# Recurrent stage of a hybrid decoder layer: three equal chunks, gate groups interleaved with the next tile, first convolution inside the last attention phase

**Profiler page.** The page is one execution under the profiler, slowest core; times in us unless marked ns, Lnnn a source line. Parts: engine busy times, 40 slices in busy tenths (PEclk is TensorE's granted clock), DMA queues, the critical chain, the costliest instruction groups (busy, mean ns, idle before and its releaser), DMA issues.

```text
span 2638.4 us, 32809 instructions; the slowest of 8 cores (2632.7 to 2638.4 us)
## 1 busy us (share of the span) xinstructions
PE 2367.8 (90%) x11341; PEld 1053.9 (40%) x11560; DVE 1295.8 (49%) x1686; ACT 909.1 (34%) x1517; POOL 164.0 (6%) x314
## 2 busy tenths in 40 slices
PE   1789998888879999999997999887999999999996
PEld 1433333333334444444444433333334444444443
DVE  5655555566573535511354545556777353111145
ACT  1225546554542012201240554565555301011033
POOL 0000000000000000011000000000000000100000
PEclk9899999889889999999998999988999999999998
DMA  8143332223236997674964433322343686654462
GB/s 215 42 91 67 61 63 50 45 52 67 50 60 145 222 218 160 134 128 80 223 208 112 79 58 68 60 43 51 64 72 65 147 215 159 113 103 78 79 211 112
DMA packets 92481, 281.77 MB, mean 107 GB/s; under 512 B 29056, under 2 KB 39424, under 8 KB 79504
## 3 DMA queue, kind: packets, MB, share of 16 engines
q0 software_dynamic: 44640, 159.40, 36.0%
q1 hardware_dynamic: 47680, 120.26, 13.6%
HBM read 390.74 MB, written 37.75 MB: 162 GB/s over the span
## 4 chain that ended last, share of the span: by engine, by line
PE 62%; DVE 17%; ACT 8%; issue 6%; DMA 5%; SPq 1%; DVEq 0%; ACTq 0%; POOL 0%; POOLq 0%
PE ps L424 61%; DVE s_all L412 9%; ACT s_all L398 7%; DMA s_all<-w_o 3%; DVE s_all L873 2%; DVE s_all L408 2%; DVE s_all L401 2%; SPq L533 1%; DMA s_all<-be_bc 1%; DVE s_all L475 1%; DVE s_all L415 1%; ACT L381 1%; DMA s_all<-s_all 1%; DVEq L202 0%; DMA s_all<-sin_t 0%
## 5 line engine op out<-in xcount | busy, mean ns | idle before, releaser
L424 PE MATMUL ps<-s_all 128*128 128x512 bf16 (+4 forms) x11069 | 2350.8, 379 | 188.0 <-ACT s_all L398 82.4
L424 PEld LDWEIGHTS ps<-s_all 128*128 128x128 bf16 (+3 forms) x11288 | 1037.1, 100 | 1496.3 <-issue 404.6
L398 ACT ACTIVATE s_all<-ps,s_all 128x512 f32<-128x512 f32 (+1 forms) x432 | 264.6, 641 | 1009.3 <-PE ps L424 858.0
L412 DVE SCALAR_TENSOR_TENSOR s_all<-s_all 128x1040 f32<-128x1040 f32 (+5 forms) x324 | 481.1, 1485 | 110.8 <-ACT s_all L398 73.0
L398 ACT ACTIVATE s_all<-s_all 128x512 f32<-128x512 f32 (+7 forms) x501 | 367.6, 737 | 423.2 <-DVE s_all L412 154.5
L412 DVE SCALAR_TENSOR_TENSOR s_all<-s_all,ps 128x512 f32<-128x512 f32 x128 | 87.5, 686 | 538.9 <-PE ps L424 538.1
L398 ACT ACTIVATE s_all<-ps 128x512 bf16<-128x512 f32 (+4 forms) x409 | 226.4, 622 | 277.5 <-PE ps L424 240.9
L401 DVE TENSOR_TENSOR s_all<-s_all 128x512 bf16<-128x512 f32 (+4 forms) x330 | 189.7, 584 | 224.4 <-ACT s_all L398 196.1
L412 DVE SCALAR_TENSOR_TENSOR s_all<-ps,s_all 128x512 f32<-128x512 f32 (+2 forms) x276 | 188.0, 723 | 89.5 <-DMA s_all<-r_s 45.2
L433 POOL DMA_DIRECT2D s_all<-w_in x196 | 103.5, 529 | 1837.5 <-PE ps L424 1812.0
L725 DVE TENSOR_TENSOR s_all<-s_all 128x1024 bf16<-128x1024 bf16 x124 | 85.4, 689 | 100.5 <-ACT s_all L398 100.5
(11 more groups left out here) (13 smaller groups left out, 115.5 us busy)
## 6 DMA issues: line engine op xcount, KB each, us to landing
s_all<-w_in POOLq DMA_DIRECT2D x196, 512.0 KB, 6.0
s_all<-x SPq DMA_DIRECT2D x32, 1024.0 KB, 8.6
s_all<-w_attn_out POOLq DMA_DIRECT2D x32, 512.0 KB, 6.7
s_all<-w_rnn_out POOLq DMA_DIRECT2D x32, 512.0 KB, 6.5
r_s<-s_all SPq DMA_DIRECT2D x16, 1024.0 KB, 5.1
s_all<-w_o POOLq DMA_DIRECT2D x32, 512.0 KB, 9.6
s_all<-r_s SPq DMA_DIRECT2D x16, 1024.0 KB, 6.6
out<-s_all SPq DMA_DIRECT2D x16, 1024.0 KB, 4.4
```

The source lines that it names most:

```text
L398: P.op("act", lambda e: e.activation(out=out, in_=in_, func=func, **kw), rd, wr)
L412: P.op("dve", lambda e: e.scalar_tensor_tensor(out=out, in0=a, scalar=s, in1=b, op0=op0, op1=op1), rd, [out])
L424: P.op("pe", lambda e: e.matmul(out, lhsT=lhsT, rhs=rhs, start=start, stop=stop), [lhsT, rhs], [out], signal=stop)
```

**Old kernel.**

| what | value |
|---|---|
| time, median of 3 runs | 2642.03 us (2641.49 to 2682.13) |
| time of the profiled execution, and its span | 2639.95 us, 2638.4 us |
| TensorE busy in the span | 2367.8 us (90%) |
| VectorE busy | 1295.8 us (49%) |
| ScalarE busy | 909.1 us (34%) |
| share of TensorE in the chain that ended last | 62% |
| share of VectorE and ScalarE in that chain | 17% and 8% |
| VectorE op on 128x1040 f32 (L412) | 1485 ns mean with 5 other forms |
| recurrent stage of pass 0, within 520 to 800 us | TensorE busy 234.74 us, granted clock 0.90 |
| recurrent stage of pass 1, within 1820 to 2080 us | TensorE busy 238.12 us, granted clock 0.96 |

**Reference program.**

```python
h = layer_norm(concat([meta, x]), ln_emb_g, ln_emb_b)      # (2064, 2048)
xr, gr, q, k, v, ga, mg = split(h @ w_in + b_in)           # w_in (2048, 12800)
# branch A: recurrent
c = causal_depthwise_conv(xr, conv_w, conv_b)              # width 4
gate_r, gate_i = sigmoid(blockdiag(c, w_ra) + b_ra), sigmoid(blockdiag(c, w_ri) + b_ri)   # 8 blocks of 256
log_a = 8 * gate_r * log_sigmoid(lam); a = exp(log_a)
u = sqrt(1 - a*a) * gate_i * c                             # the factor is 1 at position 0
h_t = a_t * h_{t-1} + u_t                                  # scan over positions
y_a = (h_t * silu(gr)) @ w_rnn_out
# branch B: rotary q and k, window of 128, meta tokens always seen, a sink per head
y_b = (attention(q, k, v) * silu(ga)) @ w_attn_out
mixed = sigmoid(mg_A) * y_a + sigmoid(mg_B) * y_b
out = layer_norm(alpha * h + mixed @ w_o + b_o)
```

**Change tried.** The 1040 columns of pass 0 are cut as 348, 346 and 346 for k, for `xr_tile` and for the gates, where they were 16, 512 and 512; pass 1 stays at two chunks of 512. `gates` takes a list of chunk projections and issues one after every third gate group; the list is the first tile of the next block (in the last block the first merge gate tile). Each tile's `decay` follows its own gate groups. The memset of the first column of `a2` is put behind the convolution that it stood ahead of. The projections and convolutions of tiles 0 and 1 are put behind the first of the four gate tiles of the last attention phase, and that phase's rate of attention items per chunk goes from 17/11 to 17/11.5.

```diff
-        chunks_m = ([(0, NMETA)] if ps == 0 else []) + chunks
+        chunks_m = [(0, 348), (348, 346), (694, 346)] if ps == 0 else chunks
...
-                        if n == NMETA:
-                            prs.append((KM[r0:r0 + 32, kh, half * 32:half * 32 + NMETA], src))
-                        else:
-                            prs.append((KT[r0:r0 + 32, kh, cs - OFF:cs - OFF + n], src))
+                        m = max(OFF - cs, 0)
+                        if m:
+                            prs.append((KM[r0:r0 + 32, kh, half * 32:half * 32 + NMETA], src[:, 0:m]))
+                        prs.append((KT[r0:r0 + 32, kh, cs + m - OFF:cs - OFF + n], src[:, m:n]))
...
-                if bi == 5:
-                    kt(0, NMETA)
-                    kt(*chunks[0])
+                if bi == 4:
+                    kt(*chunks_m[0])
...
+                if bi == 7:
+                    kt(*chunks_m[1])
...
-            kt(*chunks[1])
+            kt(*chunks_m[2])
...
-        rate[0] = 17.0 / 11.0
-        for j in range(4):
-            ga_tile(j, True)
-
-        def xr_tile(ft):
+        def xr_chunks(ft):
             f2 = ft % 2
             copy(xr[:, f2, 0:3], halo[:, ft, :])
             w = wtile(w_in_d[ft])
-            for cs, n in chunks_m:
+            def one(cs, n):
                 zb = next_z()
                 z_mm(zb, w, cs, n)
                 pump()
                 act(xr[:, f2, 3 + cs:3 + cs + n], zb[:, 0:n], AF.Identity, bias=bin_c[:, ft:ft + 1])
+            return [lambda cs=cs, n=n: one(cs, n) for cs, n in chunks_m]
...
+        def gate_group(nb, f2, gi, cs, n):
+            ft = 2 * nb + f2
+            g = wg[nb % 2]
+            dst, hb = ((tr[f2], hbra), (ti[f2], hbri))[gi]
+            b = next_s()
+            for kc in range(2):
+                mm(b[:, 0:n], g[:, gi, kc, f2 * 128:f2 * 128 + 128], xcb[:, kc, cs:cs + n], kc == 0, kc == 1)
+            act(dst[:, cs:cs + n], b[:, 0:n], AF.Tanh, scale=0.5, bias=hb[:, ft:ft + 1])
...
+        def gates(nb, between):
+            k = 0
             for f2 in range(2):
+                for gi in range(2):
                     for cs, n in chunks_m:
+                        gate_group(nb, f2, gi, cs, n)
+                        k += 1
+                        if k % 3 == 0 and between:
+                            between.pop(0)()
+                decay(2 * nb + f2)
+            while between:
+                between.pop(0)()
 
         def roots():
             act(a2[:, :, 0:W], a2[:, :, 0:W], AF.Sqrt, scale=-1.0, bias=ONE_T)
+
+        def first_column():
             if ps == 0:
                 memset(a2[:, :, 0:1], 1.0)
...
+        att_q.extend(att_items(3))
+        rate[0] = 17.0 / 11.5
+        budget[0] = 0.0
         load_wg(0)
+        ga_tile(0, True)
         xr_tile(0)
         xr_tile(1)
+        conv(0)
+        conv(1)
+        for j in range(1, 4):
+            ga_tile(j, True)
         while att_q:
             att_q.pop(0)()
-        conv(0)
-        conv(1)
         zpool[0] = [0, 1, 2, 6, 7]
-        gates(0)
-        for nb in range(1, 8):
-            decay(nb - 1)
-            xr_tile(2 * nb)
-            roots()
-            conv(2 * nb)
-            scan(2 * nb - 2)
-            scan(2 * nb - 1)
-            xr_tile(2 * nb + 1)
-            conv(2 * nb + 1)
-            load_wg(nb)
-            gr_tile(2 * nb - 2)
-            gr_tile(2 * nb - 1)
-            gates(nb)
-        decay(7)
+        for nb in range(7):
+            gates(nb, xr_chunks(2 * nb + 2))
+            roots()
+            conv(2 * nb + 2)
+            first_column()
+            scan(2 * nb)
+            scan(2 * nb + 1)
+            xr_tile(2 * nb + 3)
+            conv(2 * nb + 3)
+            load_wg(nb + 1)
+            gr_tile(2 * nb)
+            gr_tile(2 * nb + 1)
...
-        mg_tile(0, tA, TMG)
+        gates(7, mg_chunks(tA, TMG))
         roots()
+        first_column()
```

More of the change, by code:

```diff
@@ L817, in do_pass @@
                 att_q.pop(0)()
-        att_q.extend(att_items(3))
-        rate[0] = 17.0 / 11.0
-        for j in range(4):
-            ga_tile(j, True)
-        def xr_tile(ft):
+        def xr_chunks(ft):
             f2 = ft % 2
@@ L832, in xr_tile @@
                 act(xr[:, f2, 3 + cs:3 + cs + n], zb[:, 0:n], AF.Identity, bias=bin_c[:, ft:ft + 1])
+            return [lambda cs=cs, n=n: one(cs, n) for cs, n in chunks_m]
+        def xr_tile(ft):
+            for f in xr_chunks(ft):
+                f()
         def conv(ft):
@@ L841, in conv, with decay @@
             copy(xcb[:, f2, 0:W], o)
-        def gates(nb):
+        def gate_group(nb, f2, gi, cs, n):
+            ft = 2 * nb + f2
             g = wg[nb % 2]
+            dst, hb = ((tr[f2], hbra), (ti[f2], hbri))[gi]
[3 more added lines that the diff above has]
+            act(dst[:, cs:cs + n], b[:, 0:n], AF.Tanh, scale=0.5, bias=hb[:, ft:ft + 1])
+        def decay(ft):
+            f2 = ft % 2
+            u = ti[f2][:, 0:W]
+            stt(u, u, 1.0, xc[:, f2, 0:W], ALU.add, ALU.mult)
+            t = tr[f2][:, 0:W]
+            act(a2[:, f2, 0:W], t, AF.Exp, scale=cl[:, ft:ft + 1], bias=cl[:, ft:ft + 1])
+            act(t, t, AF.Exp, scale=hcl[:, ft:ft + 1], bias=hcl[:, ft:ft + 1])
+        def gates(nb, between):
+            k = 0
             for f2 in range(2):
-                ft = 2 * nb + f2
-                for gi, (dst, hb) in enumerate(((tr[f2], hbra), (ti[f2], hbri))):
+                for gi in range(2):
                     for cs, n in chunks_m:
[L849 to L861, removed]
+                        gate_group(nb, f2, gi, cs, n)
[5 more added lines that the diff above has]
+                between.pop(0)()
         def roots():
             act(a2[:, :, 0:W], a2[:, :, 0:W], AF.Sqrt, scale=-1.0, bias=ONE_T)
+        def first_column():
             if ps == 0:
@@ L891, in load_wg, with mg_chunks, one @@
             load("pool", f"wg{nb % 2}", wg[nb % 2][:], w_g_d[nb])
+        att_q.extend(att_items(3))
+        rate[0] = 17.0 / 11.5
+        budget[0] = 0.0
         load_wg(0)
+        ga_tile(0, True)
         xr_tile(0)
         xr_tile(1)
+        conv(0)
+        conv(1)
+        for j in range(1, 4):
+            ga_tile(j, True)
         while att_q:
             att_q.pop(0)()
-        conv(0)
-        conv(1)
         zpool[0] = [0, 1, 2, 6, 7]
-        gates(0)
-        for nb in range(1, 8):
-            decay(nb - 1)
-            xr_tile(2 * nb)
+        for nb in range(7):
+            gates(nb, xr_chunks(2 * nb + 2))
             roots()
-            conv(2 * nb)
-            scan(2 * nb - 2)
-            scan(2 * nb - 1)
-            xr_tile(2 * nb + 1)
-            conv(2 * nb + 1)
-            load_wg(nb)
-            gr_tile(2 * nb - 2)
-            gr_tile(2 * nb - 1)
-            gates(nb)
-        decay(7)
-        TB_ = [6, 7]
-        zpool[0] = [0, 1, 2, 6, 7]
-        def mg_tile(c, dst, t):
+            conv(2 * nb + 2)
[7 more added lines that the diff above has]
+            gr_tile(2 * nb + 1)
+        def mg_chunks(dst, t):
             w = wtile(w_in_d[t])
-            for cs, n in chunks:
+            def one(cs, n):
                 zb = next_z()
@@ L926, in mg_tile @@
                 act(dst[:, cs - OFF:cs - OFF + n], zb, AF.Tanh, scale=0.5, bias=hbin_c[:, t:t + 1])
+            return [lambda cs=cs, n=n: one(cs, n) for cs, n in chunks]
+        def mg_tile(c, dst, t):
+            for f in mg_chunks(dst, t):
+                f()
         def y_tile(c, w_d, src, dst, last):
```

**Estimate beforehand.** TensorE bounds the whole span, but a ring through three engines paces the recurrent stage. Savings of 44 us (pass 0), 13 (pass 1), 3 (k) and 15 (early convolution) make 75 us: 2567 us, range 2520 to 2605.

**Effect.** The edit saved 2.4% of the run time.

| | before | after |
|---|---|---|
| time, median | 2642.03 us | 2579.42 us (of 2578.51 and 2580.33) |
| ratio to before, 95% interval | | 0.9764 [0.9735, 0.9792] |
| profiled execution: time, span | 2639.95, 2638.4 us | 2580.33, 2578.8 us |
| mean granted clock, slowest core | 0.956 | 0.969 |

The change makes the kernel faster by 2.4%, some 62 us. (In some executions one die runs at a lower clock, whatever the kernel; every time and ratio in this table and from here on is of executions without that.)

A forecast was written before the change was run, and what follows sets the result against it.

The forecast's parts named there:

- a ring of dependent work: Recurrent stage: gates, next tile's projection, convolution, two scans, second convolution and gates again set the pace, not TensorE; 41.1 us a pass 0 block.
- The memset, 3.5 us a block: Pass 0: with the memset behind it, VectorE's convolution no longer waits for the square root; 3.5 us less a block.
- The bank wait, 2.8 us in pass 0 and 1.8 us net in pass 1: Gate groups' wait, filled by projection chunks: 2.8 us a block in pass 0; pass 1 3.0 less 1.2 for second decay product.
- the seven forecast gains: Pass 0 of the recurrent stage: 3.5 + 2.8 = 6.3 us less for each of 7 blocks, 44 us.
- The equal chunks save TensorE columns that the ring hides: Equal chunks in pass 0: saved TensorE columns hidden by the ring in the stage; 3 us counted for them in k.
- The first convolution in the attention phase, 15 us: Ahead of the first gates: removes a 6.0 us wait and some low-clock time behind it; 15 us with pass 1 alike.
- the way to the slower side: Last attention phase: convolutions hold VectorE some 12 us, exponentials delay banks, ring lengthens; about 2660 us; slower by over 2%: 0.02.
- The stage's terms: Recurrent stage: 44 us from 7 blocks of pass 0 and 13 us from pass 1.
- The other 18 us of the sum: Outside the recurrent stage: 3 us in k from equal chunks and 15 us from the first convolution in the attention phase.

**Why the prediction was right, and where its sum was off.**

The prediction said 2567 us with 2520 to 2605 as its range, faster by over 2%; measured were about 2579 us, a ratio of 0.9764 [0.9735, 0.9792].

**Main cause.** In the recurrent stage a ring of dependent work through TensorE, ScalarE and VectorE set the pace, and two cuts made it shorter: chunks of the next projection fill TensorE's wait for a PSUM bank, and in pass 0 VectorE's convolution no longer waits behind a memset for the square root. A block (from scan to scan) went from 41.3 to 35.3 us in pass 0 and from 35.7 to 32.8 us in pass 1, which is 55 of the span's 60 us. That the ring was what counted is shown by a kernel that moved a single VectorE operation of 1.24 us from ahead of the next convolution to behind it, so that the convolution began 2.4 us earlier: both passes' blocks shrank by 1.2 us and the kernel by 19 us to 2560.5 us, with TensorE's work unchanged.

**The memset, 3.5 us a block.** Right. Moved alone in the kernel before, it took a block of pass 0 from 41.3 to 37.7 us and the kernel to a ratio of 0.9887 [0.9872, 0.9903].

**The bank wait, 2.8 us in pass 0 and 1.8 us net in pass 1.** Right in mechanism and near in size for pass 0, where memset and bank wait together gave 6.0 us a block against 6.3 forecast. Pass 0 shows 36 us between its first and its eighth scan, not 44, for only six of the seven forecast gains lie there; the last interval was no shorter (34.8 us before, 35.3 after). The other gain falls ahead of the first scan, and there it was lost again: with the memset moved alone the first scan came 3.0 us earlier, with the whole change 1.5 us later. In pass 1 the term was too small: 2.9 us a block, 20 us and not 13. TensorE's idle time there fell by 1.7 us a block, as forecast, and its busy time by another 1.2 us, as the granted clock rose from 0.96 to 1.00. The sum counted waits and not the slow matmuls that follow each wait.

**"The equal chunks save TensorE columns that the ring hides", 3 us in k.** This step failed twice. In k nothing was saved: the first attention score starts at 160.4 to 163.4 us over the eight cores before and at 163.5 to 166.5 us after, some 3 us later. (The places of k's chunks among the token blocks changed with their widths, and which of the two delays it isn't shown.) In the stage, where the term was nothing, the chunks count for much: with 16, 512 and 512 columns put back, and all else of the change kept, the kernel took 2608.7 us, 29 us more, of which 21 us in the blocks of pass 0 (3.4 us in each of six) and 10.5 us ahead of its first scan. The chunk that comes between the first gate groups was then 16 columns wide; TensorE worked 1.4 us, waited 2.4 us for a bank, and ran the next projection at the lower level of its clock (0.81 over the gates, where the changed kernel has 1.00), and ScalarE waited for it. Equal chunks matter as filling that keeps waits short, not for the columns that they save. Without interleaving that use is gone: the changed kernel without it (2618.4 us) is no faster than the kernel before with only the memset moved (2612.7 us).

**The first convolution in the attention phase, 15 us.** This step failed too. Put back behind the attention phase, with all else of the change kept, the kernel kept its time (ratio 0.9772 against 0.9764, intervals that overlap nearly whole). The wait that it was to remove did go: in pass 1 the kernel before waits 14.2 us for the first gates' input. But of it little is left in the time. From the load of the cosine table, which opens pass 1, to the first scan the slowest core took 423.2 us before and 423.9 us after; the mean of the eight cores fell from 425.1 to 420.8 us, some 4 us. With the convolution put back that gain is gone, but the first scan of pass 0 comes 1.7 us earlier and the blocks take 1.3 us less in all, so that the eight cores' mean span differs by only 1.3 us (2574.3 against 2573.0 us). What the prediction gave as the way to the slower side, VectorE held for some 12 us in the attention phase, did come (1706.9 to 1718.5 us in the trace), at the cost of this term alone: behind it TensorE has waits of 5.5 and 1.8 us that the kernel before had not there. On the slowest cores, from the opening of pass 1 to its first gates, TensorE's idle time fell from 49.6 to 38.2 us, but its busy time rose from 353.2 to 365.6 us for nearly the same matmuls (1779 and 1784 weight loads), at a granted clock of 0.93 and 0.92. That the longer busy time is a clock that fell behind those waits, where before it had fallen while nothing ran, fits this but wasn't isolated.

**Where the total came out well by luck.** The stage's terms were 44 + 13 = 57 us, and the stage gave 55 us, but as 36 and 20: a gain that was lost ahead of the first scan and a clock that nobody had counted nearly cancel. The other 18 us of the sum gave 4 of the 60 us by which the profiled span fell, and there lies nearly all of the 12 us by which the forecast was off.

**The parts don't add up.** Undoing the interleaving costs 39 us, the memset 42 us and the equal chunks 29 us, 110 us against a gain of 62. Each of the three leaves a wait of 2.4 to 5.9 us in a block of pass 0, and the clock there falls to 0.91, 0.92 and 0.94; only with all three is it 1.00. The part that is put in last gets the credit for the clock.

What changed outside the stage, 1 to 3 us a stretch, stays unassigned: the eight cores of one execution differ by up to 9 us there.

**What to carry to other kernels.**

Where TensorE waits in a periodic stage, trace one period round and add up what each engine's stretch puts on the ring; only operations on it are worth shortening or moving, and an operation that merely stands ahead of the next one in program order (a memset that waits for a square root) is on it too. Fill a wait for a PSUM bank with independent matmuls about as long as the wait: here 3.3 us of work took a wait of 2.8 us down to 0.9, while a piece that was too short left 2.4 us and cost 3.4 us a block, as what followed ran at half clock. Before assigning a few us to a part of a change, see how far the cores of one execution differ in that stretch. Before moving work into another stage to hide a wait, ask what the engine that is to do it is needed for there.

**What the runs showed of the hardware.**

The granted clock of the stage was far more sensitive to single waits than I had expected. A block of pass 0 with waits of 1.36 and 0.87 us kept 1.00; one with 1.25 and 2.42 us, parted by 1.4 us of work, had 0.94 over six blocks and 0.81 in the gates; one with a single wait of 5.9 us had 0.92. The same waits did not always get the same clock. With the gates not interleaved, every core had one wait of 3.15 us a block, and seven cores ran pass 0's blocks in 36.6 us at 0.96 while the eighth took 37.6 us at 0.91 all through. With 16, 512 and 512 columns two neighbouring blocks, each with waits of 1.25 and 2.42 us, took 39.5 and 38.4 us at 0.91 and 0.96.

The Trainium skill, "TensorE: Matmul & The Clock Gate", Part 1, describes a clock that is halved unless recent activity holds it up, and says that the moment of its change depends on where a kernel's work falls in time. These blocks agree with both: it stayed at 1.00 where the waits were shortest (1.36 and 0.87 us), and the same wait of 3.15 us gave 0.91 on one core and 0.96 on seven.
